# Attention in head pairs: value products as two column tiles, row sums by additions on GpSimd and VectorE

**Profiler page.** How to read it: one execution, slowest core, us unless ns; L and a number is a source line. 1 busy time by engine, 2 the same in 40 slices (tenths; PEclk the granted TensorE clock), 3 DMA queues, 4 the chain that set the end, 5 groups by cost and what they waited for, 6 DMA issues and landing times.

```text
span 1849.9 us, 19350 instructions
## 1 busy us (share of the span) xinstructions
PE 1663.7 (90%) x7383; PEld 1087.7 (59%) x7383; DVE 803.1 (43%) x1325; ACT 419.5 (23%) x740; POOL 247.3 (13%) x354
## 2 busy tenths in 40 slices
PE   6998969999999999899898898999889889992997
PEld 5765844445476666545544565667556566661665
DVE  6569494666532121011487222222223222226785
ACT  3111143333321111011111122212112122223434
POOL 0000010000000000000000222222222222226540
PEclk9999589999999999999898999999999899995999
DMA  5692000000020100222522988877877887667881
GB/s 225 269 399 83 0 0 1 1 0 32 11 98 32 63 32 32 91 102 91 211 84 92 357 324 327 321 268 307 330 285 261 315 334 299 266 263 272 287 289 46
DMA packets 74778, 328.36 MB, mean 178 GB/s; under 512 B 13569, under 2 KB 15937, under 8 KB 64065
## 3 DMA queue, kind: packets, MB, share of 16 engines
q1 hardware_dynamic: 31344, 180.32, 24.7%
q0 software_dynamic: 35136, 113.28, 17.1%
q10 hardware_dynamic: 8208, 33.55, 4.6%
HBM read 244.24 MB, written 96.47 MB: 184 GB/s over the span
## 4 chain that ended last, share of the span: by engine, by line
PE 55%; DMA 18%; issue 15%; DVE 9%; POOL 2%; ACT 1%; POOLq 0%; SPq 0%; DVEq 0%
DMA xg<-hn_rows,idx 16%; PE psum L1850 8%; PE psum L1751 6%; PE psum L1676 6%; PE psum L1714 5%; PE psum L1868 4%; PE psum L1730 3%; PE psum L1728 3%; PE psum L1729 3%; PE psum L1837 3%; PE psum L1662 2%; PE psum L1692 2%; PE psum L1693 2%; DVE h2pre L1468 2%; PE psum L1788 2%
## 5 line engine op out<-in xcount | busy, mean ns | idle before, releaser
L1850 PE MATMUL psum<-wexp,xgT 128*128 128x256 f32 (+1 forms) x2176 | 315.5, 381 | 0.0
L1850 PEld LDWEIGHTS psum<-wexp,xgT 128*128 128x128 f32 (+1 forms) x2176 | 250.4, 153 | 80.3 <-issue 33.8
L1868 PE MATMUL psum<-wexp,lp 128*128 128x512 f32 (+1 forms) x544 | 175.3, 614 | 0.0
L531 ACT ACTIVATE lp<-psum 128x512 f32<-128x512 f32 (+1 forms) x176 | 76.7, 437 | 388.2 <-PE psum L1850 248.0
L1837 PE MATMUL psum<-const,xg 128*128 128x128 f32 x720 | 101.0, 286 | 65.0 <-DMA xg<-hn_rows,idx 62.5
L1837 PEld LDWEIGHTS psum<-const,xg 128*128 128x128 f32 x720 | 85.0, 148 | 86.3 <-DMA xg<-hn_rows,idx 71.5
L1676 PE MATMUL psum<-pexp,vaug 128*128 128x512 f32 x256 | 132.2, 598 | 0.0
L1751 PE MATMUL psum<-wout,mergedT 128*128 128x512 f32 x256 | 114.4, 607 | 5.2 <-DMA wout<-in_w_out 5.2
L531 ACT ACTIVATE pexp<-psum 128x512 f32<-128x512 f32 x128 | 76.4, 597 | 157.5 <-PE psum L1693 157.5
L805 DVE TENSOR_TENSOR sg<-sg,psum 128x512 f32<-128x512 f32 x32 | 20.6, 685 | 201.4 <-ACT sg L531 201.4
L1412 DVE COPY lp<-psum 128x128 f32<-128x128 f32 x88 | 25.7, 292 | 186.0 <-PE psum L1856 186.0
(11 more groups left out here) (284 smaller groups left out, 2445.3 us busy)
## 6 DMA issues: line engine op xcount, KB each, us to landing
wexp<-in_w_exp SPq DMA_DIRECT2D x72, 1536.0 KB, 14.2
y_rows<-lp POOLq DMA_DIRECT2D x88, 512.0 KB, 8.2
y_rows<-const ACTq DMA_DIRECT2D x1, 32768.0 KB, 89.3
wm<-in_w_merge SPq DMA_DIRECT2D x8, 1408.0 KB, 5.9
htile<-in_x SPq DMA_DIRECT2D x8, 512.0 KB, 3.6
h_rows<-htile SPq DMA_DIRECT2D x8, 512.0 KB, 2.6
hn_rows<-hntile SPq DMA_DIRECT2D x8, 512.0 KB, 2.6
late<-in_w_ple_gate SPq DMA_DIRECT2D x16, 256.0 KB, 6.3
```

The costliest lines, as they stand in the source:

```text
L531: return nc.scalar.activation(out_, in_, func, **kw)
L1850: ins = mm(psum[own_rows, 2 + b, 0:2 * F], xgT[:, b, c, own_rows], wexp[:, slot, 2 * F * c:2 * F * c + 2 * F], start=(c == 0), stop=(c == ...
L1868: ins = mm(psum[own_rows, 4 + 2 * b + nh, :], hidT[:, b, own_rows], wexp[:, slot, at:at + HALF], start=True, stop=True)
```

**Starting point.**

| What | Value |
|---|---|
| Median of 3 runs | 1859.18 us |
| Profiled execution, own time | 1851.59 us |
| Profiled execution, span | 1849.9 us |
| Mean granted TensorE clock | 0.941 |
| TensorE busy over the span | 1663.7 us (90%) |
| VectorE busy | 803.1 us (43%) |
| ScalarE busy | 419.5 us (23%) |
| GpSimd busy | 247.3 us (13%) |

**Computes.**

```python
def attend_block(q_blk):
    s = jnp.einsum('bqgrd,bkgd->bgrqk', q_blk, k, preferred_element_type=jnp.float32) * scale
    pr = jax.nn.softmax(s, axis=-1).astype(v.dtype)
    return jnp.einsum('bgrqk,bkgd->bqgrd', pr, v)
```

**Patch.** A step now serves two heads that share their keys and values, so the loop has 64 steps in eight units (a pair of heads and a half of the queries). Four score products fill two banks and one exponential takes 1024 columns. The two value products of a step write partitions 0 to 63 and 64 to 127 of one bank, each with 64 columns of weights. The columns of ones are gone. VectorE adds the exponentials of steps 0 and 2 of a unit, GpSimd makes five additions for the rest, and two steps into the next unit four float32 products with ones turn both partial sums into row sums. One reciprocal and one multiplication serve both heads.

The maxima of both heads of the first pair (18 items) come before the loop, with three pairs of banks in turn. In the loop 18 items of the next pair and the row sums share one pair of banks, and each item waits until the one before has been taken.

```diff
-MAX_STEPS = tuple(range(3, 3 + NT)) + (NT + 3,)
+STEPS = HEADS // 2 * 2 * NT
+MAX_STEPS = (0, 0, 1, 4, 4, 5, 5, 6, 6, 7, 8, 8, 9, 12, 12, 13, 13, 14)
+def score_items():
+    def maxima(pair):
+        return [(h, i) for h in (2 * pair, 2 * pair + 1) for i in range(NT + 1)]
+    first = maxima(0)
+    at = [[] for _ in range(STEPS)]
+    for pair in range(HEADS // 2 - 1):
+        for step, it in zip(MAX_STEPS, maxima(pair + 1)):
+            at[2 * NT * pair + step].append(it)
+    for u in range(STEPS // NT - 1):
+        at[NT * (u + 1) + 2].append(("sum", u))
+    order = first + [it for items in at for it in items] + [("sum", STEPS // NT - 1)]
+    return first, at, {it: m for m, it in enumerate(order)}
...
-        pexp = sb("pexp", [P, 3, HALF])
+        pexp = sb("pexp", [P, 4, 2, HALF])
...
+            for u in range(STEPS // NT):                       # GpSimd
+                if u >= 1:
+                    pool_.wait_ge(S("max_ready"), ITEM_NO["sum", u - 1] + 1)
+                for k, j in enumerate((3, 4, 5, 6, 7)):
+                    pool_.wait_ge(S("exp_done"), NT * u + j + 1)
+                    pool_.wait_ge(S("pool_added"), 5 * u + k)
+                    left = pexp[:, 1] if k == 0 else acc[:, 1]
+                    nc.gpsimd.tensor_tensor(acc[:, 1], left, pexp[:, j % 4], ALU.add).then_inc(S("pool_added"), 1)
...
-            for n in range(HEADS * 2 * NT):                    # ScalarE
+            for n in range(STEPS):
+                u, j = n // NT, n % NT
                 act.wait_ge(S("sT_ready"), n + 1)
-                if n >= 3:
-                    act.wait_ge(S("pv_done"), n - 2)
-                f(pexp[:, n % 3, :], psum[:, 4 + n % 2, :], ACT.Exp).then_inc(S("exp_done"), 1)
+                if n >= 4:
+                    act.wait_ge(S("pv_done"), n - 3)
+                if j in (4, 6):
+                    act.wait_ge(S("dve_added"), u + 1)
+                if j in (5, 7):
+                    act.wait_ge(S("pool_added"), 5 * u + 1)
+                if u >= 1 and j < 4:
+                    act.wait_ge(S("pool_added"), 5 * (u - 1) + 2 + j)
+                f(pexp[:, n % 4], psum[:, 2 + 2 * (n % 2):4 + 2 * (n % 2), :], ACT.Exp).then_inc(S("exp_done"), 1)
...
+            def take_item(it):                                 # VectorE
+                m = ITEM_NO[it]
+                b = 2 * (m % 3) if m < len(FIRST_ITEMS) else 0
                 dve.wait_ge(S("max_ready"), m + 1)
+                if it[0] == "sum":
+                    u = it[1]
+                    own.add(v.reciprocal(rsum[:], psum[:, b, :]))
+                    own.wait()
+                    v.engine_nop().then_inc(S("max_taken"), 1)
+                    v.tensor_tensor(attnT[:, u // 2, HALF * (u % 2):HALF * (u % 2) + HALF], psum[:, 6 + u % 2, :],
+                                    rsum[:], ALU.mult).then_inc(S("O_taken"), 1)
...
+            for n in range(STEPS):
+                u, j = n // NT, n % NT
+                for it in ITEMS_AT[n]:
+                    take_item(it)
+                if j == 3:
+                    dve.wait_ge(S("exp_done"), n)
+                    if u >= 1:
+                        dve.wait_ge(S("max_ready"), ITEM_NO["sum", u - 1] + 1)
+                    v.tensor_tensor(acc[:, 0], pexp[:, 0], pexp[:, 2], ALU.add).then_inc(S("dve_added"), 1)
+            take_item(("sum", STEPS // NT - 1))
...
+            def give_item(it):                                 # TensorE
+                m = ITEM_NO[it]
+                early = m < len(FIRST_ITEMS)
+                b, back = (2 * (m % 3), 2) if early else (0, 0)
+                if m > back:
+                    pe.wait_ge(S("max_taken"), m - back)
+                if it[0] == "sum":
+                    u = it[1]
+                    pe.wait_ge(S("dve_added"), u + 1)
+                    pe.wait_ge(S("pool_added"), 5 * u + 5)
+                    for e in range(2):
+                        for k in range(2):
+                            ins = mm(psum[HD * k:HD * k + HD, b, :], ones[:, 0:HD], acc[:, e, k, :],
+                                     start=(e == 0), stop=(e == 1))
...
             def attend(n):
...
-                ins = mm(psum[:, 6 + (2 * h + qh) % 2, :], vaug[:, j, h // REP, at:at + 2 * HD],
-                         pexp[:, n % 3, :], start=(j == 0), stop=(j == NT - 1))
+                for k in range(2):
+                    ins = mm(psum[HD * k:HD * k + HD, 6 + u % 2, :], vkeys[:, j, u // 4, :], pexp[:, n % 4, k, :],
+                             start=(j == 0), stop=(j == NT - 1))
...
-                o = psum[:, 4 + n % 2, :]
-                mm(o, KA[:, h // REP, keys], QA[:, h, cols], start=True, stop=False)
-                mm(o, KB[0:HD + 1, h // REP, keys], QB[0:HD + 1, h, cols], start=False, stop=True)\
-                    .then_inc(S("sT_ready"), 1)
+                for k in range(2):
+                    o = psum[:, 2 + 2 * (n % 2) + k, :]
+                    h = 2 * pair + k
+                    mm(o, KA[:, g, keys], QA[:, h, cols], start=True, stop=False)
+                    ins = mm(o, KB[0:HD + 1, g, keys], QB[0:HD + 1, h, cols], start=False, stop=True)
+                ins.then_inc(S("sT_ready"), 1)
+                for it in ITEMS_AT[n][:1]:
+                    give_item(it)
                 if n >= 1:
                     attend(n - 1)
-                k = n % (2 * NT)
-                if k in MAX_STEPS and h + 1 < HEADS:
-                    max_scores(h + 1, MAX_STEPS.index(k))
+                for it in ITEMS_AT[n][1:]:
+                    give_item(it)
```

More of the change, by code:

```diff
@@ L75 @@
 C_END = C_IOTA + P
-MAX_STEPS = tuple(range(3, 3 + NT)) + (NT + 3,)
+STEPS = HEADS // 2 * 2 * NT
[12 more added lines that the diff above has]
+    return first, at, {it: m for m, it in enumerate(order)}
+FIRST_ITEMS, ITEMS_AT, ITEM_NO = score_items()
 WOUT_PARTS = ((0, 2), (2, 4), (4, NC))
@@ L192, in build @@
                (qflat[:, 0:2 * D], qflat[:, 2 * D:4 * D], xt[:].rearrange("p i d -> p (i d)"), vflat[:, 0:2 * D])]
+        vkeys = vflat[:, 0:NT * KV * HD].rearrange("p (i g d) -> p i g d", i=NT, g=KV)
+        acc = vflat[:, T:3 * T].rearrange("p (e k n) -> p e k n", e=2, k=2)
         tmp = xt
@@ L217, in build @@
         KB = sb("KB", [P, KV, T], F32R)
-        pexp = sb("pexp", [P, 3, HALF])
+        pexp = sb("pexp", [P, 4, 2, HALF])
         smax = sb("smax", [P, HEADS, NT])
         smaxT = sb("smaxT", [NT, HEADS, P], F32R)
-        rsum = sb("rsum", [P, 2, HALF])
+        rsum = sb("rsum", [P, HALF])
         attnT = qk[:].rearrange("p i n -> p (i n)")[:, 0:4 * T].rearrange("p (c t) -> p c t", c=4)
@@ L346, in _ @@
                     load_chunk(0)
-                sp_.wait_ge(S("max_taken"), 9 * h + 9)
+                sp_.wait_ge(S("max_taken"), ITEM_NO[h, NT] + 1)
                 dma(QB[HD:HD + 1, h, :].bitcast(F32), smaxT[:, h, :].bitcast(F32)).then_inc(S(f"mrow{h % 2}"), 16)
-            sp_.wait_ge(S("O_taken"), 2 * HEADS)
+            sp_.wait_ge(S("O_taken"), HEADS)
             x_tiles = A["x"].rearrange("(i p) d -> i p d", p=P)
@@ L449, in _ @@
             nc.gpsimd.memset(cblk[:], 0.0).then_inc(S("tile_set"), 1)
-            pool_.wait_ge(S("xT_ready"), 2 * NT)
-            nc.gpsimd.memset(vaug[:], 1.0).then_inc(S("tile_set"), 1)
             pool_.wait_ge(S("ssm_done"), 1)
             nc.gpsimd.memset(KB[HD:HD + 1].bitcast(F32), 1.0).then_inc(S("tile_set"), 1)
-            pool_.wait_ge(S("tile_set"), 4)
+            pool_.wait_ge(S("tile_set"), 3)
             for i in range(NT):
@@ L467, in _ @@
             pool_.wait_ge(S("tab_ready"), 1)
-            pool_.wait_ge(S("tile_set"), 6)
+            pool_.wait_ge(S("tile_set"), 5)
             pool_.wait_ge(S("y_tail_set"), 16)
@@ L567, in take_qkv @@
                 v_ = psum[:, b + 1, KVW:2 * KVW].rearrange("p (g d) -> p g d", g=KV)
-                f(vaug[:, i, :, 0:HD], v_, ACT.Copy)
-                f(vaug[:, i, :, 2 * HD:3 * HD], v_, ACT.Copy).then_inc(S("qkv_taken"), 1)
+                f(vkeys[:, i], v_, ACT.Copy).then_inc(S("qkv_taken"), 1)
             def root_qk(half):
@@ L575, in root_qk @@
                 f(qkss[:, 1, ts], qkss[:, 0, ts], ACT.Sqrt, scale=1.0 / HD, bias=EPS).then_inc(S("qkroot"), 1)
-            act.wait_ge(S("tile_set"), 3)
             take_qkv(0)
@@ L627, in _ @@
                     f(KA[:, :, tok], src[:, 0:KV, :], ACT.Copy).then_inc(S("hi_done"), 1)
-            for n in range(HEADS * 2 * NT):
+            for n in range(STEPS):
+                u, j = n // NT, n % NT
                 act.wait_ge(S("sT_ready"), n + 1)
-                if n >= 3:
-                    act.wait_ge(S("pv_done"), n - 2)
-                f(pexp[:, n % 3, :], psum[:, 4 + n % 2, :], ACT.Exp).then_inc(S("exp_done"), 1)
-            act.wait_ge(S("O_taken"), 2 * HEADS)
+                if n >= 4:
[7 more added lines that the diff above has]
```

(70 more changed lines are left out.)

**Estimate beforehand.** It took TensorE to bound the attention loop: 191 us against 221 gains 30, less 12 us ahead of the loop and about 6 at the end, net 12. Forecast 1847 us, likely 1829 to 1867, chance 0.57 of faster by over 0.5%.

**Effect.** The kernel now needs 1.8% more time.

| | Before | After |
|---|---|---|
| Median | 1859.42 us (4 runs) | 1895.77 us (1886.57 to 1899.54, 4 runs) |
| Ratio, 95% interval | | 1.018 (1.0132 to 1.0228) |
| Span of the profiled execution | 1849.9 us | 1884.9 us |
| Mean granted TensorE clock | 0.941 | 0.914 |

The kernel became slower by 1.8%. The forecast was 1847 us, faster. The profiled execution after the change took 1886.57 us, the shortest of the four; the median lies 9 us above it, and the four clocks run from 0.908 to 0.914.

The account below looks back on a forecast made before the run.

Parts of the forecast that it names:

- TensorE bounds the loop, a step without maxima takes 1.32 us: Attention loop before the change: TensorE busy 219.98 of 221 us; a 1.32 us step is 0.46 scores plus 0.86 value product.
- Column tiles run side by side, 1.78 us a pair step: Value products in the loop: tiles overlap, so a two-head step takes 1.78 us instead of 2.64; 64 steps save 55 us.
- An item takes about 2.0 us through the single pair of banks: Maxima in the loop: product, 1.22 us reduction and hand-over take about 2.0 us; TensorE has 0.9 us other work between neighbours.
- 52 us for a pair with maxima: Loop time for a pair of heads with maxima: 52 us, 58 before; the last pair 35 us.
- After each sum, over 5 us of VectorE: Behind each row sum: reciprocal (3.35), multiplication and addition on VectorE hold the bank and the exponential for over 5 us.
- Twelve us ahead of the loop, six at the end: Around the loop: nine more items at 1.22 us cost 12 us ahead; GpSimd's chain and last sum expose about 6.
- GpSimd's addition about 2.5 us: Partial sums in each unit: about 2.5 us per 1024-column addition, so five fit in a unit of at least 14 us.
- The forecast's way to the other side: GpSimd additions at 5 us set units at 25 us; loop near 200, kernel about 1870 us; slower overall had chance 0.14.
- The sum: The whole attention loop: 191 us forecast against 221 before, a gain of 30 us.

**Why the prediction was wrong.**

**Main cause.** The kernel is slower because the changed attention stops TensorE behind the row sums, for 2.0 us behind each of the first five and 1.5 to 1.6 us behind the last two in the loop, and behind six of these seven its granted clock fell from 2.4 to 1.2 GHz, for 10 to 14 us (3 us behind the sixth). In the loop the clock has a mean of 0.83 (0.99 before), with 77 us at half clock, the first 12.5 us of the loop included. With nothing changed but the steps at which the maxima are given, so that none is asked for right behind a sum, the clock stayed at 1.00 from 307 to 490 us, the merge began 24.6 us sooner, and the kernel took 1864.1 us, ratio to before 1.0041 in place of 1.018. TensorE's idle time was not less for it, 16 us of those 183 us in place of 14. What the clock costs by itself was seen with GpSimd's additions left out: a pair of heads with 34 us at half clock took 66.2 us, and the next one, with the same work in the same order at full clock, 53.5 us. That the low clock costs the time is shown; which waits bring it down is shown for this schedule only.

**"TensorE bounds the loop, a step without maxima takes 1.32 us."** Right for the kernel before: it was busy for 221.98 of 222 us at a clock of 0.99. The clock stood at full speed from 285 us to the end of that loop without a pause; the prediction carried this over, unsaid, to a loop with waits in it.

**"Column tiles run side by side, 1.78 us a pair step."** The overlap is right: two tiles take 1.01 us from their start to the next product's, where one full-width product takes 0.86. The step was mis-sized: it took 2.15 us. With one full-width product instead (one head's values left out) it took 1.78, and the difference stands where full-width and tiled products meet. Before the change no such passage stood around the value product. The Trainium skill says in "TensorEngine Tiling (Array Packing)", Key Properties, that changing the tiling mode drains TensorE; the trace agrees, with 0.35 us a step for going in and out.

**"An item takes about 2.0 us through the single pair of banks."** Right: with the maxima moved, steps with two items (two products for the maxima, each with its reduction) took 4.09 us. "52 us for a pair with maxima" became 55.1 us there, at full clock. In the changed kernel the pairs, read from the starts of their score products, took 62.0, 65.2 and 64.4 us.

**"After each sum, over 5 us of VectorE."** The hold was foreseen and mis-sized: 6.6 us, because VectorE's addition took 2.6 us beside GpSimd's and 1.22 us when GpSimd's additions were left out. The step that failed is what was made of the hold: it entered the sum only as waiting time, at full clock. That the wait also changes the clock was in no term of the sum. With a copy in place of the reciprocal the hold fell to 2.6 us (the addition took 1.22 us there too, since it ended before GpSimd's began), the clock of the loop from 307 us to 490 us was 0.97, and the attention ended 34.8 us sooner; the seven pauses behind row sums had been 13.3 us together.

**"Twelve us ahead of the loop, six at the end."** Nearly right: 10 and 7 us (nine reductions at 1.22 us are 11, not 12). At the end TensorE waits for the last four of GpSimd's additions (518.2 to 528.0 us), and the sum then runs at half clock, 528.2 to 531.9.

**"GpSimd's addition about 2.5 us."** Right, 2.36 us. The forecast's way to the other side, GpSimd as the pacemaker at 5 us an addition (1870 us; by its own terms, 1859 - 21 + 12 + 15, it is 1865), was the nearer side but not the mechanism. Leaving out all its additions did bring the kernel to 1858.9 us, but through VectorE's shorter addition, fewer falls of the clock and 5.5 us at the end.

**The sum.** The loop was forecast at 191 us and took 235, 44 more. Moving the maxima returned 24.6 us to the attention. With them moved the loop took 211 us, its four pairs of heads 58.2, 55.2, 55.1 and 42.2 us where the forecast had 52, 52, 52 and 35. Of these 20 us the tile changes are some 10, if they count only in the 28 or so steps that TensorE alone paces (28 x 0.35, an estimate; no run has it at a steady clock: with the maxima moved and one full-width product the clock fell to a mean of 0.87 and the kernel took 1874.9 us). The rest was not taken apart. What the trace shows of it: the first pair ran at half clock until 305 us (the changed kernel until 302, the kernel before until 285), and two pauses of 1.5 us stand in the last pair.

**What to carry to other kernels.**

In a loop that keeps TensorE busy without a pause, price a new wait twice: its own length, and the time at half clock behind it, here mostly 10 to 14 us for a pause of 2. Of time at half clock more than a third was lost here (12.7 us of 34). Look for where another engine's long operations stand in front of a short one that TensorE needs at once, and move the request: the same work in another order was worth 1.4% of the whole kernel. When a change leaves TensorE with less to do, check that it doesn't now arrive early at a wait.

**What the runs showed of the hardware.**

- Less work for TensorE went with a slower kernel. With the moved schedule, one full-width product in place of two tiles (one head's values left out) shortened free steps from 2.15 to 1.80 us and the ratio to before rose from 1.0041 (1.0022 to 1.006) to 1.0078 (1.0053 to 1.0103), at a loop clock of 0.87 in place of 1.00.
- A mean of idle time does not tell the clock. TensorE was busy for 168.86 of 183 us at a clock of 0.83 in the changed kernel, and for 166.75 of 183 us at 1.00 with the maxima moved.
- Nor does the length of one pause. The clock fell behind each of five pauses of 2.04 us in the changed kernel, behind three of five of 1.58 us and none of two of 2.25 us with the maxima moved and one full-width product, behind none of five of 0.9 us with the maxima moved, but behind two of five of 0.63 to 0.67 us with GpSimd's additions left out. With a copy for the reciprocal it fell twice, for 3 and 7 us, with no pause above 0.4 us near. What decides is not settled by these runs.
- VectorE's addition of two operands in SBUF took 2.59 us when it began 0.87 us after a GpSimd addition (365.14 and 366.01 us) and 1.22 us without one: beside GpSimd's it ended 1.1 us behind GpSimd's end, as if it had begun only then. The Trainium skill states in "SBUF — State Buffer", Who interferes with whom, that such an instruction contends with a GpSimd instruction that reads SBUF; the traces agree. The maxima, which read PSUM, kept their 1.22 us.
- The reciprocal takes 3.36 us for 512 columns, on 64 partitions and on 128.
